# x tiles asked for ahead of constants and second positions, constants multiplied behind the first norm, second sines behind the copies of v

## The diff under test

The order in which SyncE asks for data becomes: positions of tile 0, constants, x of tile 0, the two small tables of constants, x of tile 1, positions of tile 1, x of tiles 2 and 3. GpSimd does five steps of tile 0's angles, then waits for x of tile 0 and asks for four weight chunks, then does the rest of tile 0's and all of tile 1's angles. VectorE multiplies the lambda constants after the multiplications of the first norm instead of ahead of everything; ScalarE's exponentials for them move behind the sines of tile 0. The sines of tile 1 move from ahead of the copies of v to behind the last of the eight. For the first layer of the first sequence the norm matmuls of the second half move from behind (6, 1) to behind (8, 1) in TensorE's order, its squares from copies 4 to 11 to copies 8 to 15, and its roots from behind copy 15 to behind copy 19. The two small tables land in a part of bA instead of tFs, and an unused identity goes.

```diff
@@ -30,7 +30,6 @@
 C_GMIX, C_GX, C_GFFN, C_GFIN, C_GMEM, C_CONVW, C_INVF, C_INVFLO = 0, 16, 32, 48, 56, 64, 88, 89
 C_IDENT, C_PERM, NCONST = 96, 224, 352
 LAMG = 4 * 64 + 128
-MOFF = 1024 - C_IDENT
 
 class Tally:
 
@@ -167,7 +166,6 @@
     tF = [tFs[:, i * TC:(i + 1) * TC] for i in range(4)]
     wb = [sb("wb%d" % i, [128, KC, 128], BF16) for i in range(NSLOT)]
     cst = sb("cst", [128, C_IDENT], F32)
-    identb = sb("identb", [128, 128], BF16)
     permb = sb("permb", [128, 128], BF16)
     onesD = sb("onesD", [128, 128], BF16)
     ones1 = sb("ones1", [128, 128], BF16)
@@ -180,6 +178,8 @@
     gsub = sb("gsub", [128, 128], F32)
     zr = sb("zr", [128, 4], F32)
     ssb = sb("ssb", [128, 18], F32)
+
+    early = bA[:, 7, :].bitcast(F32)
     pp = [st.enter_context(nc.psum_tensor("pp%d" % i, [128, 1024], F32)) for i in range(4)]
     ps = [pp[b // 2][:, (b % 2) * 512:(b % 2) * 512 + 512] for b in range(8)]
     memn = lambda k: E[k // 4][:, (k % 4) * MEM:(k % 4 + 1) * MEM]
@@ -342,11 +342,11 @@
 
         load_positions(0, 0)
         e.dma_start(out=cst[:], in_=consts[:, 0:C_IDENT]).then_inc(*d_cst.tick("cst", 16))
-        e.dma_start(out=tFs[:, 0:DEPTH * LAMG], in_=lamg.partition_broadcast(128)).then_inc(*d_lamg.tick("lamg", 16))
-        e.dma_start(out=tFs[:, 1024:1024 + NCONST - C_IDENT], in_=consts[:, C_IDENT:NCONST]).then_inc(*d_cmat.tick("cmat", 16))
         load_x(0, 0)
+        e.dma_start(out=early[:, 0:DEPTH * LAMG], in_=lamg.partition_broadcast(128)).then_inc(*d_lamg.tick("lamg", 16))
+        e.dma_start(out=early[:, DEPTH * LAMG:DEPTH * LAMG + 128], in_=consts[:, C_PERM:NCONST]).then_inc(*d_cmat.tick("cmat", 16))
+        load_x(0, 1)
         load_positions(0, 1)
-        load_x(0, 1)
         load_x(0, 2)
         load_x(0, 3)
         load_positions(0, 2)
@@ -400,15 +400,17 @@
         for g in range(2):
             load(g)
         pool.wait_ge(*d_cst.at("cst"))
-        for _ in angle_steps(e, pool, 0, 0):
-            pass
+        first = angle_steps(e, pool, 0, 0)
+        for _ in range(5):
+            next(first)
 
         for half in range(2):
             pool.wait_ge(*d_x[half].at(0))
         for g in range(2, NSLOT):
             load(g)
-        for _ in angle_steps(e, pool, 0, 1):
-            pass
+        for steps in (first, angle_steps(e, pool, 0, 1)):
+            for _ in steps:
+                pass
         later = [angle_steps(e, pool, 0, t) for t in (2, 3)]
         g = NSLOT
         for L in LAYERS:
@@ -501,6 +503,8 @@
                 n = (i - 4) * 2 + t % 2
                 g = use(L, "qkv", 12 * half + i)
                 pe.wait_ge(*copied.at((g, t)))
+                if L == LAYERS[0]:
+                    pe.wait_ge(*ready.at("perm"))
                 take(6 + n % 2, (roped, (*L, i, t, "sin")))
                 e.matmul(ps[6 + n % 2][:, 0:TC], lhsT=permb[:], rhs=E[n % 2][:, 0:TC], start=True, stop=True).then_inc(*rotated.tick((*L, i, t)))
 
@@ -523,7 +527,7 @@
                         if turn is not None:
                             rotate(*turn)
                         turn = (half, i, t)
-                    if half == 0 and (i, t) == ((1, 0) if L[1] else (6, 1)):
+                    if half == 0 and (i, t) == ((1, 0) if L[1] else (6, 1) if L[0] else (8, 1)):
                         norms((L, 0), 1)
                 rotate(*turn)
 
@@ -691,7 +695,7 @@
             residual(L, "ff2_3", 0, tile_of(bA), whole)
             residual(L, "ff2_3", 1, tile_of(bA), whole, after={1: lambda: then_norms(0)})
 
-        pe.wait_ge(*ready.at("bV"))
+        pe.wait_ge(*ready.at("eps_s"))
         for L in LAYERS:
             s, l = L
             if l == 0:
@@ -781,12 +785,14 @@
                         elif half == 1:
                             act.wait_ge(*rotated.at((*L, 11, t - 2)))
                         copy(g, t, E[t % 2][:, 0:TC], ps[bank_of((g, t))][:, 0:TC])
-                    if half == 0 and l == 0 and 4 <= n < 12:
+                    if L == (0, 0) and (half, n) == (0, 7):
+                        sines(0, 1)
+                    if half == 0 and l == 0 and (4 if s else 8) <= n < (12 if s else 16):
                         next(entry)
                         next(entry)
-                    if half == 0 and n == (15 if l == 0 else 2):
+                    if half == 0 and n == (2 if l else 15 if s else 19):
                         roots((L, 0), 1)
-                    if L == (0, 0) and (half, n) in ((0, 17), (1, 7)):
+                    if L == (0, 0) and (half, n) in ((0, 21), (1, 7)):
                         sines(0, 2 + half)
 
         def attention(L):
@@ -885,11 +891,7 @@
                 if L[1] == DEPTH - 1 and L[0] + 1 < NSEQ:
                     sines(L[0] + 1, blk)
 
-        for l in range(DEPTH):
-            for i in range(2):
-                act.wait_ge(*ready.at(("lam", l, i)))
-                e.activation(out=lams[:, 2 + i:3 + i], in_=lams[:, i:i + 1], func=AF.Exp).then_inc(*lams_act.tick((l, i)))
-        act.wait_ge(*ready.at("bV"))
+        act.wait_ge(*ready.at("eps_s"))
         for L in LAYERS:
             s, l = L
             if l == 0:
@@ -900,7 +902,10 @@
                     root((L, 0), t)
                 if s == 0:
                     sines(0, 0)
-                    sines(0, 1)
+                    for l_ in range(DEPTH):
+                        for i in range(2):
+                            act.wait_ge(*ready.at(("lam", l_, i)))
+                            e.activation(out=lams[:, 2 + i:3 + i], in_=lams[:, i:i + 1], func=AF.Exp).then_inc(*lams_act.tick((l_, i)))
             qkv(L)
             attention(L)
             squares_after((L, 1), 0, L, "mix")
@@ -1141,30 +1146,32 @@
                         for t in ALL:
                             add(use(L, "ff2_%d" % blk, c), c, t)
 
-
-        dve.wait_ge(*d_cmat.at("cmat"))
-        e.tensor_copy(out=identb[:], in_=tFs[:, MOFF + C_IDENT:MOFF + C_IDENT + 128]).then_inc(*ready.tick("ident"))
-        e.tensor_copy(out=permb[:], in_=tFs[:, MOFF + C_PERM:MOFF + C_PERM + 128]).then_inc(*ready.tick("perm"))
+        def constants():
+
+            dve.wait_ge(*d_cmat.at("cmat"))
+            e.tensor_copy(out=permb[:], in_=early[:, DEPTH * LAMG:DEPTH * LAMG + 128]).then_inc(*ready.tick("perm"))
+            dve.wait_ge(*d_lamg.at("lamg"))
+            for l in range(DEPTH):
+                base = l * LAMG
+                for i in range(2):
+                    if (l, i) != (0, 0):
+                        dve.wait_ge(*ready.at(("lam", l - 1 if i == 0 else l, 1 - i)))
+                    e.tensor_tensor(out=O[0][:, 0:64], in0=early[:, base + 128 * i:base + 128 * i + 64], in1=early[:, base + 128 * i + 64:base + 128 * i + 128], op=ALU.mult).then_inc(*ready.tick(("lamt", l, i)))
+                    dve.wait_ge(*ready.at(("lamt", l, i)))
+                    if l:
+                        dve.wait_ge(*lams_act.at((l - 1, i)))
+                    e.tensor_reduce(out=lams[:, i:i + 1], in_=O[0][:, 0:64], axis=AX.X, op=ALU.add).then_inc(*ready.tick(("lam", l, i)))
+                dve.wait_ge(*lams_act.at((l, 1)))
+                e.tensor_tensor(out=neglam[:, l:l + 1], in0=lams[:, 3:4], in1=lams[:, 2:3], op=ALU.subtract).then_inc(*ready.tick(("diff", l)))
+                dve.wait_ge(*ready.at(("diff", l)))
+                e.tensor_scalar_add(out=neglam[:, l:l + 1], in0=neglam[:, l:l + 1], scalar1=-LAMBDA_INIT[l]).then_inc(*ready.tick(("neglam", l)))
+
+
         e.memset(onesD[:], 1.0 / D).then_inc(*ready.tick("onesD"))
         e.memset(ones1[:], 1.0).then_inc(*ready.tick("ones1"))
         e.memset(eps_n[:], 1e-6).then_inc(*ready.tick("eps_n"))
         e.memset(eps_s[:], 1e-5).then_inc(*ready.tick("eps_s"))
-        dve.wait_ge(*d_lamg.at("lamg"))
         dve.wait_ge(*d_cst.at("cst"))
-        for l in range(DEPTH):
-            base = l * LAMG
-            for i in range(2):
-                if (l, i) != (0, 0):
-                    dve.wait_ge(*ready.at(("lam", l - 1 if i == 0 else l, 1 - i)))
-                e.tensor_tensor(out=O[0][:, 0:64], in0=tFs[:, base + 128 * i:base + 128 * i + 64], in1=tFs[:, base + 128 * i + 64:base + 128 * i + 128], op=ALU.mult).then_inc(*ready.tick(("lamt", l, i)))
-                dve.wait_ge(*ready.at(("lamt", l, i)))
-                if l:
-                    dve.wait_ge(*lams_act.at((l - 1, i)))
-                e.tensor_reduce(out=lams[:, i:i + 1], in_=O[0][:, 0:64], axis=AX.X, op=ALU.add).then_inc(*ready.tick(("lam", l, i)))
-            dve.wait_ge(*lams_act.at((l, 1)))
-            e.tensor_tensor(out=neglam[:, l:l + 1], in0=lams[:, 3:4], in1=lams[:, 2:3], op=ALU.subtract).then_inc(*ready.tick(("diff", l)))
-            dve.wait_ge(*ready.at(("diff", l)))
-            e.tensor_scalar_add(out=neglam[:, l:l + 1], in0=neglam[:, l:l + 1], scalar1=-LAMBDA_INIT[l]).then_inc(*ready.tick(("neglam", l)))
         e.memset(bV[:].rearrange("p b (h d) -> p b h d", d=129)[:, :, :, 128], 1.0).then_inc(*ready.tick("bV"))
```

(2 more changed lines are left out.)

## The computation

```
cos, sin = rotary_tables(positions)
memn = rms_norm(mem, mem_norm_g)
h = x
for l in range(2):
    xn = rms_norm(h, norm_mix_g[l])
    q, k, v, b_gate, c_gate, hc = split(xn @ w_in[l])            # 6 x 512 columns
    q, k = apply_partial_rotary(q, cos, sin), apply_partial_rotary(k, cos, sin)
    lam = exp(sum(lam_q1[l] * lam_k1[l])) - exp(sum(lam_q2[l] * lam_k2[l])) + lambda_init
    attn_out = diff_attention(q, k, v, lam, subln_g[l], lambda_init)   # softmax 1 - lam * softmax 2, causal
    conv_out = short_gated_conv(b_gate, c_gate, hc, conv_w[l])         # 3 taps
    h = h + concat(attn_out, conv_out) @ w_mix_out[l]
    h = h + cross_attention(rms_norm(h, norm_x_g[l]), memn, ...)       # 256 memory tokens
    h = h + square(relu(rms_norm(h, norm_ffn_g[l]) @ w_ff1[l])) @ w_ff2[l]
return rms_norm(h, final_g)
```

## The kernel as it stood

| what | value |
|---|---|
| time, median of 3 | 4113.19 us (4112.72 to 4114.28) |
| the profiled execution's own time | 4137.05 us |
| its span on the slowest core (core 1) | 4135.9 us; the other cores 4104.7 to 4129.6 us |
| TensorE matmuls busy | 3992.9 us, 97% |
| VectorE, ScalarE, GpSimd busy | 49%, 41%, 13% |
| TensorE busy from 0 to 40 us | 7.28 us |
| TensorE busy from 40 to 180 us | 121.00 us of 140 |

### One profiled run, no edit

One profiled execution on the slowest core, in us unless ns is written; L12 is line 12 of the kernel. 1 busy time (PEld: TensorE's weight loads), 2 busy tenths in 40 slices (PEclk: granted clock), 3 DMA queues, 4 the chain that ended last, 5 costly groups with the idle time before them and its releaser, 6 DMA issues.

```text
span 4135.9 us, 69676 instructions; the slowest of 8 cores (4104.7 to 4135.9 us)
## 1 busy us (share of the span) xinstructions
PE 3992.9 (97%) x24544; PEld 1935.9 (47%) x24544; DVE 2009.9 (49%) x4023; ACT 1675.3 (41%) x2675; POOL 534.7 (13%) x912
## 2 busy tenths in 40 slices
PE   5999999999999999999979999999999999999998
PEld 3444544444554454444445445444445444444443
DVE  3555435443655434544466543444436555254335
ACT  4367452111357644111344764411133675441113
POOL 5211201000111111100101111110011111110000
PEclk8789999999999999999989999999999999999999
DMA  5211634222421253322382135332234114542224
GB/s 136 44 22 31 104 52 64 39 39 39 69 44 28 52 95 54 57 41 41 52 207 43 26 53 92 54 56 39 39 52 67 30 27 67 83 65 42 39 39 120
DMA packets 148223, 242.33 MB, mean 59 GB/s; under 512 B 49328, under 2 KB 49968, under 8 KB 143280
## 3 DMA queue, kind: packets, MB, share of 16 engines
q0 software_dynamic: 103680, 188.79, 30.3%
q1 hardware_dynamic: 44208, 49.09, 4.1%
HBM read 401.39 MB, written 16.78 MB: 101 GB/s over the span
## 4 chain that ended last, share of the span: by engine, by line
PE 90%; DVE 4%; issue 2%; DMA 2%; ACT 1%; POOL 1%; DVEq 0%; ACTq 0%; SPq 0%; POOLq 0%
PE pp L459 71%; PE pp L577 7%; PE pp L563 4%; PE pp L518 2%; PE pp L472 2%; PE pp L665 1%; PE pp L643 1%; DMA hT<-xT 1%; PE pp L617 1%; PE pp L660 1%; DMA outT<-hT 1%; DVE bX L934 1%; PE pp L505 1%; ACT E L828 1%; DVE hT L944 1%
## 5 line engine op out<-in xcount | busy, mean ns | idle before, releaser
L459 PE MATMUL pp<-bX,wb 128*128 128x512 bf16 x8704 | 2025.3, 382 | 0.0
L459 PEld LDWEIGHTS pp<-bX,wb 128*128 128x128 bf16 x8704 | 828.2, 98 | 938.2 <-issue 79.3
L459 PE MATMUL pp<-bA,wb 128*128 128x512 bf16 x4608 | 1024.0, 379 | 0.0
L966 DVE TENSOR_TENSOR hT<-pp,hT 128x512 f32<-128x512 f32 x768 | 527.2, 690 | 644.7 <-PE pp L459 643.8
L882 ACT ACTIVATE tFs<-pp 128x512 f32<-128x512 f32 x512 | 305.5, 598 | 1210.1 <-PE pp L459 1180.6
L382 POOL DMA_DIRECT2D wb<-wst x720 | 382.7, 532 | 2909.5 <-PE pp L459 2680.2
L459 PEld LDWEIGHTS pp<-bA,wb 128*128 128x128 bf16 x4608 | 449.4, 98 | 535.1 <-issue 1.7
L828 ACT ACTIVATE E<-pp 128x1024 bf16<-128x1024 f32 (+1 forms) x576 | 553.7, 975 | 272.5 <-PE pp L577 262.8
L1132 DVE TENSOR_TENSOR bA<-tFs 128x512 bf16<-128x512 f32 x512 | 353.8, 692 | 513.3 <-ACT tFs L882 513.3
L577 PE MATMUL pp<-bV,E 128*128 128x129 bf16 x4352 | 350.2, 223 | 31.7 <-DVE O L1029 20.6
L577 PEld LDWEIGHTS pp<-bV,E 128*128 128x128 bf16 x4352 | 255.7, 98 | 177.4 <-issue 174.1
(11 more groups left out here) (90 smaller groups left out, 2084.4 us busy)
## 6 DMA issues: line engine op xcount, KB each, us to landing
wb<-wst POOLq DMA_DIRECT2D x720, 256.0 KB, 3.7
hT<-xT SPq DMA_DIRECT2D x16, 1024.0 KB, 14.4
outT<-hT SPq DMA_DIRECT2D x16, 1024.0 KB, 6.4
U<-memT SPq DMA_DIRECT2D x4, 1024.0 KB, 7.4
U<-pos SPq DMA_DIRECT2D x8, 256.0 KB, 4.2
bA<-obw SPq DMA_TRANSPOSE x128, 2.3
tFs<-lamg SPq DMA_DIRECT2D x1, 384.0 KB, 8.0
gsub<-lamg SPq DMA_DIRECT2D x4, 64.0 KB, 8.7
```

What stands on the lines that cost most here:

```text
L459: m = e.matmul(ps[b][:, 0:n], lhsT=wb[g % NSLOT][:, k, :], rhs=act_of(k, t), start=(k == 0), stop=(k == KC - 1))
L966: e.tensor_tensor(out=res(c, t), in0=ps[bank_of((g, t))][:, 0:TC], in1=res(c, t), op=ALU.add).then_inc(*added.tick((g, t)))
```

## Timing with the edit

About level: a run takes 0.26% less time than it did.

The changed kernel took 4103.60 us (median of 13 executions, from 4100.83 us), the kernel before 4115.07 us in the same rounds; the ratio is 0.9974, with an interval from 0.9964 to 0.9984. The change makes the kernel about 11 us faster.

The account below looks back on a forecast made before the run. TensorE was taken as the chain of waits for 90% of the span, so time saved early should stay saved. About 20 us gained less 6 us lost gave 14 us, or 4099 us, with 4090 to 4108 in 8 of 10 cases.

Parts of the forecast that it names:

- x of tile 1 some 10 us earlier, v at about 30: Start of the kernel: x of tile 1 follows tile 0 directly, landing some 10 us earlier; v begins at about 30 us.
- Eight groups of v and two of q or k done when the sines of tile 1 end, near 55: By GpSimd's tile 1 end near 55 us, TensorE has eight v and two q/k groups done, before only at about 76.
- the lambda exponentials would eat a microsecond or two: During v: ScalarE waits for the lambda exponentials before it copies, which takes a microsecond or two off the gain.
- Gain to here: about 20 us: Sum of the earlier x of tile 1 and copies of v ahead of tile 1's sines, less the lambda exponentials: about 20 us.
- The loss is about 6 us: Second half's norm four groups later, 9.4 us; VectorE waits with 2 to 3 us of rotary work done: about 6 us lost.
- The other side, about 4122 us: Case of a slower kernel: tile 1 no earlier, VectorE's wait costs 9.4 us, 11.31 us return at lambda exponentials; about 4122 us.
- the 11.31 us wait: TensorE's stand after six groups of v before the change, as ScalarE held its copies behind tile 1's sines: 11.31 us.

## Looking back

### Why the prediction was right, and one term too large

The prediction was 4099 us, 4090 to 4108, and faster at 0.80: 20 us gained up to the first rotation of q and k, less 6 us lost because the norm of the second half (the second norm) comes four groups of q and k later. Measured were 4103.60 us and a gain of about 11 us, so it was right in direction and range, and 3 us too high in the gain.

**Main cause.** The kernel is faster because TensorE begins v earlier and hardly stands inside it any more: on core 4 v began at 30.52 us instead of 39.91, and the wait inside it went from 12.38 us to 1.14. The two are worth about the same. With both parts taken back the kernel takes 4114.26 us, 2.0 us over the kernel before in the same rounds (4112.28). From there, asking for x of tile 1 early gains 5.5 us alone (4108.80; with it goes GpSimd's new order, not tested apart), copying v ahead of the sines of tile 1 gains 6.1 us alone (4108.13, from two executions), and with both it is the changed kernel (4102.73, and 4101.60 in a second set of rounds).

**x of tile 1 some 10 us earlier, v at about 30: right.** v began at 28.8 to 30.9 us on all cores; before at 40 to 41 us on four cores and at 33 to 35 us on the other four. With the x tile put back late, the four late cores span 4102.9 to 4106.5 us and the early ones 4097.2 to 4102.6: the slowest core is one of the late ones, so the gain of those counts. The early norm of tile 1 also lets ScalarE make the sines of tile 0 sooner, and with them free the buffer for GpSimd's steps of tile 1: on core 4 these began at 36.38 us instead of 44.26, and the last sine came at 55.37 instead of 63.71.

**Eight groups of v and two of q or k done when the sines of tile 1 end, near 55: right.** The last sine started at 55.37 us and the first rotation came at 56.73 on core 4. With the sines put ahead of the copies again TensorE stood 12.55 us, and the first rotation came 9 us later with the last sine at nearly the same time. So the sines' end is what both orders wait for, and the new order puts two more groups of v and two of q or k (3.73 and 3.40 us on core 4) ahead of it. That the lambda exponentials would eat a microsecond or two was right for most cores: TensorE's wait there was 1.14 us on core 4, and from nothing to 3.3 us on the eight.

**"Gain to here: about 20 us": the step that was mis-sized.** It set the changed kernel's 56 us against 76 us of core 1, whose granted clock was 0.75 in that stretch of the profiled execution, and which was one of the four cores to get tile 1 late. On cores 2 to 7, which ran at 0.88 or more there, the first rotation before came at 73.4 to 74.8 us on the three late ones and at 67.6 to 69.1 on the three early ones. Measured against 56.0 the gain to this point is 18.2 us on the late cores, which set the end, and 15.3 us over all six. One core's row at a low clock was taken for the kernel's.

**"The loss is about 6 us" for the later second norm: the right cause, a little too large.** The prediction let VectorE wait four groups of 2.35 us, 9.4 us, of which 2 to 3 us of work were done already; by its own terms that is 6 to 7 us. The 2.35 us are again core 1's: on core 4 before, a group with its rotation came every 1.94 us. VectorE did wait, 7.2 to 9.3 us, but TensorE lost less. From the first rotation to the first scores the changed kernel needs 94.3 to 95.1 us, the kernel before 90.0: 4 to 5 us are given back. With the norm alone put back to its place the stretch is 90.5 us, and TensorE's waits for VectorE in it are 7.4 us instead of 11.2, so most of the loss is that norm's. Yet the time falls only by 2.3 us (4101.60 to 4099.28), because ScalarE then does the norm's squares earlier and the first rotation comes 1.3 us later. The later place is thus a cost of the change, by some 2 us.

**What stays open.** The late cores gain 18.2 us at the first rotation and 13.0 us at the first scores (164.2 us before on cores 2, 4 and 7, 151.2 after on all), the time 10.5 us (4113.19 to 4102.73). No run shows where the last 2 to 3 us go. From the first scores to the end the cores of the changed kernel need 3944.3 to 3950.5 us, and the slowest core of the profile, core 4, is the one that needs longest.

**The other side, about 4122 us: did not come.** Its conditions were that tile 1 lands no earlier, that VectorE's wait costs its whole 9.4 us, and that the 11.31 us wait comes back at the lambda exponentials. On core 4 v began 9.4 us earlier, VectorE's wait cost TensorE about 4 us, and the wait at the exponentials was 1.14 us. The lambda constants behind the first norm are worth nothing that shows: the kernel without the two main parts, which keeps them and the later norm, took 2.0 us more than the kernel before, about what the later norm alone costs, and its interval does not exclude that nothing changed.

### What to carry to other kernels

Where an engine works in program order, look for work that is ready but stands behind work that waits on a slow producer; here moving the eight copies ahead of two waiting sines gave as much as loading the data 10 us earlier (6.1 and 5.5 us), and the two added. A gain in one stretch is only worth what the next bound stretch lets through: here 15 us at the first rotation became 10 us at the first scores, since VectorE had to wait for the later norm and TensorE for VectorE, and a place that suits the old order of work (here that of the second norm) has to be tried again in the new one. Read a milestone on all cores before a term of a sum is taken from one of them.

### What the runs showed of the hardware that was not expected

**The two cores of a pair do not get their data alike.** Before, core 5 asked for its six x transfers at 20.82 us, core 4 at 22.66. Core 5 squared the second half of tile 1 at 30.89, core 4 at 37.20. Busy time by stretch of the kernel before, core 4 and then core 5 (the last two figures are the DMA share and GB/s):

```profile
24.00:28.00 4.00, 0.76 (x2) 0.10 (x1) 1.63 (x3) 1.35 (x3) 3.18 (x4) 1.00 1.00 145
28.00:32.00 4.00, 0.00 (x0) 0.00 (x0) 4.00 (x5) 0.00 (x0) 2.21 (x4) 1.00 0.99 285
```

```profile
24.00:28.00 4.00, 1.31 (x3) 0.21 (x2) 1.08 (x2) 2.03 (x5) 3.33 (x6) 1.00 0.98 407
28.00:32.00 4.00, 2.48 (x5) 0.52 (x5) 4.00 (x7) 3.19 (x7) 0.50 (x1) 0.57 1.08 308
```

From 24 to 28 us the core that asked 1.8 us earlier moved 407 GB/s while the other, with its DMA engines as busy, moved 145. Part of this is the start of the transfers, which is slow on both: in the first 4 us behind its own request core 5 moved 201 GB/s and core 4 78, in the next 4 us 422 and 245. In the kernel before and in that with the x tile put back late, each of the pairs 0 and 1, 2 and 3, 4 and 5, 6 and 7 has one core that starts v at 33 to 35 us, always the one that asked first, and one at 39 to 41. The Trainium skill, "HBM Reference", section "Specifications (TRN2)", says that the two cores of a domain share its bandwidth; the rows fit that, but an equal part for each at every moment they do not show (407 and 145). That the shared memory is the cause was not tested. With the early request all eight cores start v within 2.1 us.

**A wait of TensorE can cost more than itself.** After the wait of 3.80 us in the changed kernel, run again, core 4, the next group of eight matmuls took 3.62 us, that ahead of the wait 1.89: the lower of its two levels, 1.2 GHz, against 2.4. Not every such wait does this: on core 1 of the same run the rotation behind a wait of 3.11 us took 0.38 us, as at the upper level. The granted clock of core 4 from 80 to 100 us was 0.88 in the first profile of the changed kernel, and 0.97 from 60 to 80, where TensorE was busy for 19.89 us. The Trainium skill, "TensorE: Matmul & The Clock Gate", section "HAM oscillation — how this bites in real kernels", says that work behind a long idle gap starts at the lower clock; the wait of 3.80 us agrees.
